# Hybrid decoder layer on 8 cores: TensorE turns the attention weights directly behind the scores, ahead of the woven matmuls

## The chip, the cores and the metric

The kernel runs as one program on the 8 NeuronCores of one Trainium2 chip. Each core computes 256 of the 2048 positions of the output, from its own rotated copy of the input; the cores exchange nothing. The metric is the device time in microseconds (us) of the slowest core. The kernel before takes 804.72 us (median of 3 runs, 803.29 to 805.97).

## The reference, cut to what matters

One layer: three causal mixers (stick-breaking attention, a gated linear recurrence, a short convolution) work on the same normalised input, each is projected to 1024 columns, the three are merged by sigmoid gates, projected once more and added to the input before a LayerNorm. The change lies in the attention:

```python
def _stick_breaking(q, k, v):                      # 8 heads x 64, blocks of 128 positions
    z = jnp.einsum('bthd,bshd->bhts', qf[:, t0:t1], kf[:, :t1]) * scale
    log_1m_beta = jnp.where(mask, -jax.nn.softplus(z), 0.0)
    log_surv = lax.cumsum(log_1m_beta, axis=3, reverse=True) - log_1m_beta
    a = jnp.where(mask, jnp.exp(jax.nn.log_sigmoid(z) + log_surv), 0.0)
    outs.append(jnp.einsum('bhts,bshd->bthd', a, vf[:, :t1]))
```

So a weight is sigmoid(z) times the product of 1 - sigmoid(z) over all later keys. The gates and projections that are woven between the attention's matmuls are

```python
    merged = (jax.nn.sigmoid(g_a) * (y_a @ w_branch[l, 0])
              + jax.nn.sigmoid(g_b) * (y_b @ w_branch[l, 1])
              + jax.nn.sigmoid(g_c) * (y_c.astype(dt) @ w_branch[l, 2]))
    y = (merged @ w_out[l]).astype(jnp.float32)
```

## The kernel before

There are three stages: `prefix` (keys, values and the recurrence's state for all positions), `mixers` (recurrence and convolution of the own positions) and `attention_and_output`. All products are made of three passes over a split of each float32 operand into a high and a low part (`three_passes`, L84). The change touches the last stage alone.

**Units.** The attention is cut into 64 units (`ATT`): head by head (8), in each head four blocks of 512 keys from the latest to the earliest, and in each block the two blocks of 128 own queries. A unit goes through five steps, each on its own engine:

1. `scores(u)`, TensorE: the scores of 128 queries against 512 (or 384) keys into the PSUM tile `c_z` (L1586, L1592, at a head's start also L1591).
2. `sigmoids(u)`, ScalarE: sigmoid(z) into `c_hit` (L1691) and sigmoid(-z) in place (L1693).
3. `scan(u)`, VectorE: the running product from the right into `c_left` (L1780).
4. `weights(u)`, GpSimd: `c_hit` times `c_left` (L1911), which completes the weights and raises `a_done`. A copy of one column (L1908) may go ahead of it.
5. `turn(u)`, TensorE: transposes `c_hit` in 3 or 4 pieces into the PSUM tile `c_t` (L1598). It waits for `a_done` of its unit. `high(u)` on ScalarE (L1699) and `low(u)` on VectorE (L1787) then split the turned weights into `c_aT_hi` and `c_aT_lo`, and `weighted_values` (L1612, eight matmuls into `c_o`) multiplies them by the values once for every two units. `fold_parts` (L1624) follows at each head's end.

**Slots.** Each engine runs a loop over slots n = 0, 1, 2, ... and the order of its work is written out by hand. In slot n TensorE issues `scores(n)`, then the woven steps of slot n, then `turn(n - 2)` (`LAG` is 2), and then, in every second slot, the weighted values of units n - 4 and n - 3. A woven step is three matmuls of 256 columns of the gate or branch products (L84 with `c_acc`); a slot of the first 64 has 3 or 4 of them, so 9 or 12 matmuls. ScalarE's order in slot n is `sigmoids(n)`, `high(n - 2)`, then what the woven steps ask of it: a split of weights into their high part (`w_hi`, L70) or the sigmoid of a gate (L1725). VectorE's is `scan(n)`, `low(n - 2)`, then its part (`w_lo`, L76, or a gated product). GpSimd's is `weights(n)`, then its part (`w_lo` of the second half of a weight unit, L76).

**What ties them.** Each engine takes its instructions in order and waits on semaphores: `turn(u)` on `a_done` of unit u and `lo_done` of unit u - 2, `scores(u)` on `scanned` of unit u - 2, `sigmoids(u)` on `turned` of unit u - 3 (there are three buffers of `c_hit`), `weighted_values` on `lo_done` of both units. `w` is one pair of weight buffers; DMAs fill `w_raw` from the queue of SyncE.

Of the kernel before, what the change touches and what calls it, by code (L numbers as in the profile page):

```python
# [60 lines left out]
def after(eng, sem, value):  # L61

    if value > 0:
        eng.wait_ge(sem, value)
# [1281 lines left out]
NA = len(ATT)  # L1346
LAG = 2
# [6 lines left out]
def keys_of(u):  # L1354

    _, j, b = ATT[u]
    return KC - OWN + (b + 1) * P if j == NKC - 1 else KC
# [39 lines left out]
def steps_until(n):  # L1397

    if n < NA:
        return BEFORE + (WOVEN - BEFORE) * (n + 1) // NA  # L1400
    if n < NA + TAIL:
        return WOVEN + (BRANCH_A - WOVEN) * (n + 1 - NA) // TAIL
    return min(NSTEPS, BRANCH_A + 8 * (n + 1 - NA - TAIL))
# [5 lines left out]
def steps_in(n):  # L1409
    return range(steps_until(n - 1) if n else 0, steps_until(n))  # L1410


def attention_and_output(nc, sem, g, w, par, x, w_all, scr, out):

    with ExitStack() as ctx:
# [86 lines left out]
        def branch(n):  # L1502

            i, _, pair, _ = BANKS[n]
            return (C_UNITS[i] - U_BRANCH) // 2, pair
# [72 lines left out]
        def _(pe):  # L1578
            def scores(u):
                hd, j, b = ATT[u]  # L1580
                width = keys_of(u)
                if u % PER_HEAD == 0 and hd:
                    pe.wait_ge(k_loaded[hd % 2], 32 * ((hd + 1) // 2))
                after(pe, scanned, u - 1)
                z, keys = z_ps[u % 2], k_hl[hd % 2][:, j * KC:j * KC + width]
                nc.tensor.matmul(z[:, 0:width], q_hl[:, hd, b * P:(b + 1) * P], keys, start=True, stop=False)  # L1586
                if j == NKC - 1:

                    if u == 0:
                        pe.wait_ge(later_made, 3)  # L1590
                    nc.tensor.matmul(z[:, width - P:width], ident_r[:], later[:], start=False, stop=False)  # L1591
                nc.tensor.matmul(z[:, 0:width], q_lh[:, hd, b * P:(b + 1) * P], keys, start=False, stop=True).then_inc(z_done, 1)  # L1592

            def turn(u):
                pe.wait_ge(a_done, u + 1)
                after(pe, lo_done, u - 1)
                for k in range(keys_of(u) // P):
                    mm = nc.tensor.transpose(t_ps[u % 2][:, k, :], hit[u % HITS][:, k * P:(k + 1) * P], ident[:])  # L1598
                mm.then_inc(turned, 1)

            def weighted_values(c):

                hd, j, _ = ATT[QBLK * c]
                pe.wait_ge(lo_done, QBLK * (c + 1))
                if j == NKC - 1:
                    if hd:
                        pe.wait_ge(v_loaded[hd % 2], 16 * ((hd + 1) // 2))
                    after(pe, o_copied, hd)
                for k in range(KC // P):
                    c0 = P if j == NKC - 1 and k == KC // P - 1 else 0  # L1610
                    for part in (aT_hi, aT_lo):
                        mm = nc.tensor.matmul(o_ps[:, c0:OWN], v_hl[hd % 2][:, j * KC // P + k, :], part[c % 2][:, k, c0:OWN],  # L1612
                                              start=j == NKC - 1 and k == 0 and part is aT_hi,
                                              stop=j == 0 and k == KC // P - 1 and part is aT_lo)
                mm.then_inc(av_done, 1)

            def fold_parts(hd):

                pe.wait_ge(o_copied, hd + 1)
                if hd == 0:  # L1620
                    pe.wait_ge(fold_made, 4)
                if hd % 2 == 0:
                    after(pe, ya_done, hd // 2)
                nc.tensor.matmul(y_ps[:], fold[:, hd % 2, :], o_hl[:], start=hd % 2 == 0, stop=hd % 2 == 1  # L1624
                                 ).then_inc(folded, 1)
# [41 lines left out]
            for n in range(SLOTS):  # L1667
                if n == 0:
                    for s in range(BEFORE):
                        step(s)  # L1670
                if n < NA:
                    scores(n)
                for s in steps_in(n):
                    if s >= BEFORE:
                        step(s)
                if 0 <= n - LAG < NA:
                    turn(n - LAG)
                v = n - LAG - 1
                if 0 <= v < NA and v % QBLK == QBLK - 1:
                    weighted_values(v // QBLK)  # L1680
                hd, u = divmod(n - PER_HEAD - LAG - 2, PER_HEAD)
                if u == 0 and 0 <= hd < HEADS:
                    fold_parts(hd)
# [330 lines left out]
```

## Time and profile before

| | |
|---|---|
| median of 3 runs | 804.72 us |
| profiled execution, time | 802.96 us |
| its span, from first to last instruction of the slowest core | 801.3 us |
| spans of the 8 cores | 791.1 to 801.3 us |
| mean granted TensorE clock of the cores | 0.983 to 0.991 |
| attention's slots in the slowest core (first scores to the last weighted values) | from 572.9 to 748 us |

A profile is of one execution, of the slowest core. Busy time is the union of an engine's instructions; matmuls overlap in it, since each is shown from its start to its modelled end, so what one costs in a dense row is the distance from its start to the next one's start. "PEld" is the loading of a matmul's stationary operand. A row of the timeline gives start, length, engine, line, operation, tiles, and, in brackets, how long the engine had been idle before it and what ended that; neighbours of one kind may be merged (x4).

### The profile page before, as it was taken

The numbers are of one execution on the slowest core, as the hardware profiler recorded it, in microseconds if no ns is written. First come the engines' busy times: TensorE is split into PE (matmuls) and PEld (weight loads), VectorE is DVE, ScalarE is ACT, GpSimd is POOL, SyncE is SP. The second block draws the span as 40 slices with busy tenths as digits, with TensorE's granted clock in tenths as the row PEclk, the third lists the DMA queues.
The fourth block names the chain that finished last, engine by engine and source line by source line (L and its number), as shares of the span: only waits on it lengthen the run. The fifth ranks groups of instructions, "written<-read, shape, count | busy, mean of one in ns | idle before, by whom it ended". The sixth has DMA issues, their size and how long they took to land. (4 is left out here: it accounts for less than half of the span.)

```text
span 801.3 us, 13563 instructions; the slowest of 8 cores (791.1 to 801.3 us)
## 1 busy us (share of the span) xinstructions
PE 747.6 (93%) x5476; PEld 702.0 (88%) x5476; DVE 444.6 (55%) x636; ACT 334.5 (42%) x549; POOL 224.3 (28%) x231
## 2 busy tenths in 40 slices
PE   3769999899999999999999899998899999999995
PEld 2557779899999889998899899998899999999995
DVE  5787463143234330023400189959687987898587
ACT  5465644222112131121311232444587777777441
POOL 0000021202102120011300355401376767697120
PEclk9999999999999999999999999999999999999998
DMA  8993643664423010010010558494477595683572
GB/s 252 329 310 90 157 124 120 198 212 146 169 80 93 1 60 7 1 66 1 16 51 2 161 158 222 125 246 143 133 182 191 144 231 147 185 214 103 158 198 118
DMA packets 52720, 111.01 MB, mean 139 GB/s; under 512 B 4913, under 2 KB 26417, under 8 KB 51634
## 3 DMA queue, kind: packets, MB, share of 16 engines
q1 hardware_dynamic: 38832, 90.22, 39.4%
q10 hardware_dynamic: 13826, 19.93, 8.1%
q8 instruction: 43, 0.70, 0.4%
q14 instruction: 19, 0.16, 0.1%
HBM read 89.16 MB, written 18.87 MB: 135 GB/s over the span
## 5 line engine op out<-in xcount | busy, mean ns | idle before, releaser
L84 PE MATMUL a_acc<-w_hi,a_hp_hi 128*128 128x256 f32 x448 | 129.6, 289 | 2.7 <-DVE a_ev L699 2.7
L84 PE MATMUL a_acc<-w_lo,a_hp_hi 128*128 128x256 f32 x448 | 127.2, 284 | 0.0
L84 PE MATMUL a_acc<-w_hi,a_hp_lo 128*128 128x256 f32 x448 | 127.2, 284 | 0.0
L76 POOL TENSOR_TENSOR w_lo<-w_raw,w_hi 128x1024 fp32r<-128x1024 f32 x25 | 61.1, 2443 | 170.3 <-ACT w_hi L70 170.3
L84 PE MATMUL a_acc<-a_hp_hi,w_hi 128*128 128x512 f32 (+1 forms) x256 | 99.1, 387 | 6.8 <-DVE a_hp_lo L684 6.5
L84 PE MATMUL a_acc<-a_hp_lo,w_hi 128*128 128x512 f32 (+1 forms) x256 | 95.0, 371 | 0.0
L84 PE MATMUL a_acc<-a_hp_hi,w_lo 128*128 128x512 f32 (+1 forms) x256 | 95.0, 371 | 0.0
L84 PEld LDWEIGHTS a_acc<-w_hi,a_hp_hi 128*128 128x128 f32 x448 | 85.5, 191 | 3.1 <-DVE a_ev L699 3.1
L1911 POOL TENSOR_TENSOR c_hit<-c_hit,c_left 128x512 f32<-128x512 f32 (+1 forms) x64 | 75.3, 1179 | 43.8 <-DVE c_left L1780 42.3
L84 PEld LDWEIGHTS a_acc<-w_lo,a_hp_hi 128*128 128x128 f32 x448 | 85.3, 190 | 0.0
L84 PEld LDWEIGHTS a_acc<-w_hi,a_hp_lo 128*128 128x128 f32 x448 | 85.2, 190 | 0.0
L84 PE MATMUL b_acc<-ho_hi,w_hi 128*128 128x256 f32 (+1 forms) x256 | 75.0, 293 | 4.9 <-DVE w_lo L76 2.9
L70 ACT ACTIVATE w_hi<-w_raw 128x1024 fp32r<-128x1024 f32 x66 | 67.7, 1054 | 27.0 <-PE b_acc L84 13.9
L84 PE MATMUL b_acc<-ho_hi,w_lo 128*128 128x256 f32 (+1 forms) x256 | 73.8, 288 | 0.0
L84 PE MATMUL b_acc<-ho_lo,w_hi 128*128 128x256 f32 (+1 forms) x256 | 73.5, 287 | 0.0
L1780 DVE TENSOR_TENSOR_SCAN c_left<-c_z,c_left,c_hit 128x512 f32<-128x512 f32 x48 | 61.4, 1279 | 20.3 <-ACT c_z L1693 15.4
L76 DVE TENSOR_TENSOR w_lo<-w_raw,w_hi 128x1024 fp32r<-128x1024 f32 x41 | 62.1, 1524 | 17.4 <-ACT w_hi L70 17.0
L84 PEld LDWEIGHTS a_acc<-a_hp_hi,w_hi 128*128 128x128 f32 x256 | 48.9, 191 | 15.4 <-DVE a_hp_lo L684 6.5
L804 DVE COPY state<-a_st 128x128 f32<-128x128 f32 x4 | 1.0, 286 | 103.6 <-PE a_st L370 103.6
L84 PE MATMUL c_acc<-ho_hi,w_hi 128*128 128x256 f32 x192 | 54.4, 283 | 2.4 <-PEq L1957 2.4
L84 PEld LDWEIGHTS a_acc<-a_hp_hi,w_lo 128*128 128x128 f32 x256 | 48.9, 191 | 8.7
L84 PEld LDWEIGHTS a_acc<-a_hp_lo,w_hi 128*128 128x128 f32 x256 | 49.1, 192 | 6.9
(262 smaller groups left out, 1886.8 us busy)
## 6 DMA issues: line engine op xcount, KB each, us to landing
w_raw<-in_w_all SPq DMA_DIRECT2D x66, 512.0 KB, 5.5
a_wm<-in_w_mod SPq DMA_DIRECT2D x16, 512.0 KB, 17.5
values<-a_ev ACTq DMA_DIRECT2D x32, 256.0 KB, 2.3
b_raw<-in_w_all SPq DMA_DIRECT2D x16, 512.0 KB, 4.2
a_arena<-in_x SPq DMA_DIRECT2D x12, 512.0 KB, 8.1
keys<-a_ev ACTq DMA_DIRECT2D x24, 256.0 KB, 3.8
a_arena<-in_w_mod SPq DMA_DIRECT2D x8, 512.0 KB, 5.1
k_hl<-keys SPq DMA_DIRECT2D x8, 512.0 KB, 8.1
```

Of the source, the lines that this page charges most:

```text
L70: return nc.scalar.activation(w["hi"][unit % 2][:, cols], w["raw"][place][:], ACT.Copy)
L76: return engine.tensor_tensor(w["lo"][unit % 2][:, cols], w["raw"][place][:], w["hi"][unit % 2][:, cols].bitcast(F32), ALU.subtract)
L84: mm = nc.tensor.matmul(out, a, b, start=start and n == 0, stop=stop and n == 2)
L804: nc.vector.tensor_copy(state[:, 2 * b + hd, :], st_ps[hd][:, 0:P]).then_inc(state_done, 1)
L1780: nc.vector.tensor_tensor_scan(to[:, 0:width][:, ::-1], miss[:, 0:width][:, ::-1], hit[u % HITS][:, 0:width][:, ::-1], start, ALU.mult, AL ...
L1911: nc.gpsimd.tensor_tensor(hit[u % HITS][:, 0:width], hit[u % HITS][:, 0:width], to[:, 1:width + 1], ALU.mult).then_inc(a_done, 1)
```

## The change

In each slot the transposes of unit n - 2 are issued directly behind the scores of unit n, and the woven steps behind the transposes. The order on all other engines is the same, as is the number of instructions on every engine.

```diff
                 if n < NA:
                     scores(n)
+                if 0 <= n - LAG < NA:
+                    turn(n - LAG)
                 for s in steps_in(n):
                     if s >= BEFORE:
                         step(s)
-                if 0 <= n - LAG < NA:
-                    turn(n - LAG)
                 v = n - LAG - 1
                 if 0 <= v < NA and v % QBLK == QBLK - 1:
                     weighted_values(v // QBLK)
```

TensorE's row in slot 57 before, from the last scores of unit 57 to the first of unit 58 (`c_z` holds scores, `c_acc` woven products, `c_t` the turned weights of unit 55):

```order
L1592 MATMUL c_z<-c_k_hl,q_lh 128x512
L84 MATMUL c_acc<-ho_hi,w_hi 128x256
L84 MATMUL c_acc<-ho_lo,w_hi 128x256
L84 MATMUL c_acc<-ho_hi,w_lo 128x256
L84 MATMUL c_acc<-ho_hi,w_hi 128x256
L84 MATMUL c_acc<-ho_lo,w_hi 128x256
L84 MATMUL c_acc<-ho_hi,w_lo 128x256
L84 MATMUL c_acc<-ho_hi,w_hi 128x256
L84 MATMUL c_acc<-ho_lo,w_hi 128x256
L84 MATMUL c_acc<-ho_hi,w_lo 128x256
L1598 MATMUL c_t<-ident,c_hit 128x128 x4
L1586 MATMUL c_z<-c_k_hl,q_hl 128x512
```

The same place now:

```order
L1592 MATMUL c_z<-c_k_hl,q_lh 128x512
L1598 MATMUL c_t<-ident,c_hit 128x128 x4
L84 MATMUL c_acc<-ho_hi,w_hi 128x256
L84 MATMUL c_acc<-ho_lo,w_hi 128x256
L84 MATMUL c_acc<-ho_hi,w_lo 128x256
L84 MATMUL c_acc<-ho_hi,w_hi 128x256
L84 MATMUL c_acc<-ho_lo,w_hi 128x256
L84 MATMUL c_acc<-ho_hi,w_lo 128x256
L84 MATMUL c_acc<-ho_hi,w_hi 128x256
L84 MATMUL c_acc<-ho_lo,w_hi 128x256
L84 MATMUL c_acc<-ho_hi,w_lo 128x256
L1586 MATMUL c_z<-c_k_hl,q_hl 128x512
```

The four transposes have moved ahead of nine woven matmuls.

TensorE's row in slot 20 before, a slot with weighted values (`c_o`), which here follow the turn of unit 18 and need units 16 and 17:

```order
L1586 MATMUL c_z<-k_hl,q_hl 128x512
L1592 MATMUL c_z<-k_hl,q_lh 128x512
L84 MATMUL c_acc<-y_bc,w_hi 128x256 x2
L84 MATMUL c_acc<-y_bc,w_lo 128x256
L84 MATMUL c_acc<-y_bc,w_hi 128x256 x2
L84 MATMUL c_acc<-y_bc,w_lo 128x256
L84 MATMUL c_acc<-y_bc,w_hi 128x256 x2
L84 MATMUL c_acc<-y_bc,w_lo 128x256
L1598 MATMUL c_t<-ident,c_hit 128x128 x4
L1612 MATMUL c_o<-c_aT_hi,v_hl 128x256
```

The same place now:

```order
L1586 MATMUL c_z<-k_hl,q_hl 128x512
L1592 MATMUL c_z<-k_hl,q_lh 128x512
L1598 MATMUL c_t<-ident,c_hit 128x128 x4
L84 MATMUL c_acc<-y_bc,w_hi 128x256 x2
L84 MATMUL c_acc<-y_bc,w_lo 128x256
L84 MATMUL c_acc<-y_bc,w_hi 128x256 x2
L84 MATMUL c_acc<-y_bc,w_lo 128x256
L84 MATMUL c_acc<-y_bc,w_hi 128x256 x2
L84 MATMUL c_acc<-y_bc,w_lo 128x256
L1612 MATMUL c_o<-c_aT_hi,v_hl 128x256
```

The weighted values now follow the woven matmuls; between the scores of the slot and the weighted values stands the same work as before.

## Rows read from the trace of the kernel before

**Rows 1.** The page: busy us, share of the span and instructions of each engine.

```profile
PE 747.6 (93%) x5476; PEld 702.0 (88%) x5476; DVE 444.6 (55%) x636; ACT 334.5 (42%) x549; POOL 224.3 (28%) x231
```

**Rows 2.** Busy us of PE, PEld, DVE, ACT, POOL; clock, DMA share, GB/s.

```profile
572.00:757.00 185.00, 182.81 (x1415) 175.18 (x1414) 148.46 (x159) 136.90 (x245) 128.49 (x133) 1.00 0.67 177
```

**Rows 3.** Who waited for whom, 572 to 750 us: total us, times, longest.

```profile
ACT c_aT_hi L1699 <- PE c_t L1598: 24.4, 41, 3.2
...
PEld c_o L1612 <- DVE c_aT_lo L1787: 3.9, 8, 1.0
...
PE c_o L1612 <- DVE c_aT_lo L1787: 2.1, 4, 0.8
...
PEld c_t L1598 <- POOL c_hit L1911: 0.2, 1, 0.2
```

**Rows 4.** Timeline of PE in slot 32: first step, turn of unit 30, what follows.

```profile
655.41 0.28 PE L84 MATMUL c_acc<-ho_hi,w_hi 128*128 128x256 f32 x1
...
656.48 0.60 PE L1598 MATMUL c_t<-ident,c_hit 128*128 128x128 f32 x4
656.83 0.36 PE L1612 MATMUL c_o<-c_aT_hi,c_v_hl 128*128 128x256 f32 x1
```

**Rows 5.** Timeline of POOL, the products of units 29 and 30.

```profile
651.03 1.10 POOL L1911 TENSOR_TENSOR c_hit<-c_hit,c_left 128x512 f32<-128x512 f32 x1 [0.71 <-DVE c_left L1780]
652.09 2.39 POOL L76 TENSOR_TENSOR w_lo<-w_raw,w_hi 128x1024 fp32r<-128x1024 f32 x1
...
654.68 1.29 POOL L1911 TENSOR_TENSOR c_hit<-c_hit,c_left 128x512 f32<-128x512 f32 x1
```

**Rows 6.** Groups of POOL by line, 572 to 750 us.

```profile
L76 POOL TENSOR_TENSOR w_lo<-w_raw,w_hi 128x1024 fp32r<-128x1024 f32 x13 | 31.2, 2399 | 1.2 <-ACT w_hi L70 1.2
```

**Rows 7.** Timeline of POOL, the product of unit 59.

```profile
729.64 2.38 POOL L76 TENSOR_TENSOR w_lo<-w_raw,w_hi 128x1024 fp32r<-128x1024 f32 x1
...
732.23 1.28 POOL L1911 TENSOR_TENSOR c_hit<-c_hit,c_left 128x512 f32<-128x512 f32 x1
```

**Rows 8.** Timeline of PE in slot 61: first step, turn of unit 59, next scores.

```profile
732.45 0.28 PE L84 MATMUL c_acc<-ho_hi,w_hi 128*128 128x256 f32 x1
...
733.57 0.66 PE L1598 MATMUL c_t<-ident,c_hit 128*128 128x128 f32 x4
733.98 0.48 PE L1586 MATMUL c_z<-c_k_hl,q_hl 128*128 128x512 f32 x1
```

**Rows 9.** Timeline of PE and POOL, unit 1, the first of the short turns.

```profile
578.44 0.28 PE L84 MATMUL c_acc<-ho_hi,w_hi 128*128 128x256 f32 x1
...
579.86 0.60 PE L1598 MATMUL c_t<-ident,c_hit 128*128 128x128 f32 x4
...
577.66 1.09 POOL L1911 TENSOR_TENSOR c_hit<-c_hit,c_left 128x512 f32<-128x512 f32 x1 [1.18 <-DVE c_left L1780]
```

**Rows 10.** Timeline of PE, slot 20, then slot 65, a turn between woven matmuls.

```profile
623.81 0.60 PE L1598 MATMUL c_t<-ident,c_hit 128*128 128x128 f32 x4
625.18 0.39 PE L1612 MATMUL c_o<-c_aT_hi,v_hl 128*128 128x256 f32 x1 [0.77 <-DVE c_aT_lo L1787]
...
744.93 0.60 PE L1598 MATMUL c_t<-ident,c_hit 128*128 128x128 f32 x4
745.28 0.37 PE L84 MATMUL c_acc<-ho_hi,w_hi 128*128 128x256 f32 x1
745.48 0.28 PE L84 MATMUL c_acc<-ho_lo,w_hi 128*128 128x256 f32 x1
```

**Rows 11.** Timeline of PE in slot 64: the last large stall.

```profile
741.09 0.60 PE L1598 MATMUL c_t<-ident,c_hit 128*128 128x128 f32 x4
742.09 0.38 PE L1612 MATMUL c_o<-c_aT_hi,c_v_hl 128*128 128x256 f32 x1 [0.40 <-DVE c_aT_lo L1787]
```

**Rows 12.** Timeline of DVE, two of its own `w_lo` splits.

```profile
621.20 2.15 DVE L76 TENSOR_TENSOR w_lo<-w_raw,w_hi 128x1024 fp32r<-128x1024 f32 x1
...
711.77 1.21 DVE L76 TENSOR_TENSOR w_lo<-w_raw,w_hi 128x1024 fp32r<-128x1024 f32 x1
```

## The prediction, on record before the changed kernel ran

> **What bounds the kernel now.** I first read the page's busy times: TensorE is busy for 93% of the span, no other engine for more than 55% [rows 1]. The view by windows says the same of the stage that the change touches: of 185 us PE is busy for 182.8, VectorE for 148.5, ScalarE for 136.9, GpSimd for 128.5, at a granted clock of 1.00, the 2.4 GHz level [rows 2]. So whatever TensorE waits there is added to the time one for one, and whatever it no longer waits is taken off. The view of waits then says for what it waits: for the low parts ahead of the weighted values (3.9 us on the weight loads, 2.1 us on the matmuls, partly the same time) and almost never for the weights ahead of a turn (0.2 us, once) [rows 3]. The turn is thus asked for late enough today. ScalarE on the other hand waits 24.4 us for turns in 41 places [rows 3]; that idle time costs nothing by itself. The rest is a question of how late: by how much each turn starts after its weights are done.
>
> **The margin of a turn, and what the move takes from it.** In slot 32 the first woven matmul starts at 655.41 and the turn of unit 30 at 656.48 [rows 4]. The nine matmuls between cost 1.07 us (twelve in every fourth slot, 1.42 us), and by just so much the turn will be asked for earlier. GpSimd's product for unit 30 runs from 654.68 to 655.97 [rows 5], so the margin is 656.48 - 655.97 = 0.51 us. Moved up, the turn is asked for at 655.41, and the weights come 0.56 us later. With the 0.06 us that pass between the end of a product and the start of a turn that waits for it (below), TensorE stands for 0.62 us, and the nine woven matmuls behind the turn, which need nothing of it, stand with it.
>
> Why this unit is short: GpSimd does the product of unit 29, then 2.39 us of a `w_lo` split, and only then the product of unit 30 [rows 5]. There are 13 such splits in the stage, 31.2 us [rows 6], and GpSimd hardly waits ahead of them (1.2 us in all), so an earlier turn does not bring them forward.
>
> The tightest case is unit 59: a split from 729.64, then the product until 732.23 + 1.28 = 733.51 [rows 7], and the turn at 733.57 [rows 8]. That gives the 0.06 us, and a margin of nothing: woven matmuls from 732.45, turn at 733.57, so the move makes TensorE stand for 1.12 us. Units 15 and 55 are like it (margin 0.06 each).
>
> I took the same difference for all 64 units, product's end to turn's start. 21 are shorter than the woven matmuls ahead of the turn plus 0.06; the first is unit 1 (577.66 + 1.09 = 578.75 against 579.86, margin 1.11, woven matmuls 1.42 from 578.44, short by 0.37) [rows 9], the last but one unit 59. The shortfalls in us, by unit: 1: 0.37; 4, 5, 6: 0.67, 1.03, 0.17; 10: 0.60; 14, 15: 0.51, 1.22; 20: 0.62; 28, 30: 0.07, 0.62; 38, 40: 0.51, 0.86; 44: 0.61; 49, 50, 52: 0.18, 0.60, 0.45; 54, 55: 0.66, 1.06; 58, 59, 60: 0.75, 1.12, 0.35. Together 13.0 us.
>
> They aren't all paid. When TensorE stands at the turn of unit u, the scores of units u + 1 and u + 2 have been issued already and their sigmoids, scans and products go on. The wait is a present to the next two turns; from the third on everything has shifted alike. So from each shortfall I take off the waits of the two units before it. What is left: 1: 0.37; 4, 5: 0.67, 0.35; 10: 0.60; 14, 15: 0.51, 0.71; 20: 0.62; 28, 30: 0.07, 0.55; 38, 40: 0.51, 0.35; 44: 0.61; 49, 50, 52: 0.18, 0.42, 0.03; 54, 55: 0.63, 0.43; 58, 59: 0.75, 0.38. **The new waits are 8.7 us**, in 19 places.
>
> **The restart.** After a turn that had to wait the next matmul starts 733.98 - 733.57 = 0.41 us behind it [rows 8], after one that didn't 656.83 - 656.48 = 0.35 us [rows 4]. That is 0.05 us more, 19 times: +0.9 us.
>
> **The change of neighbours.** Woven matmuls now follow the transposes; the trace has this once: turn at 744.93, matmuls at 745.28 and 745.48 [rows 10], so 0.35 and then 0.20 us, where a woven matmul otherwise costs 0.12. With weighted values or scores behind the turn the first distance is the same 0.35 [rows 4]; the longer second one is there too today. That transposes follow scores does not occur before. They cost 0.11 us each behind woven matmuls, so over 64 turns a change of a tenth of a turn's 0.35 us would be 2 us either way; I take nothing, as the scores ahead are longer and hide the weight load better.
>
> **What the move gives back.** The weighted values of slot 20 start 1.37 us after the turn [rows 10] instead of 0.35, so 1.0 us is lost there. Such losses come in ten places: slot 20 and its like in slot 42 about 1.0 each, 0.65 in slot 64 (742.09 - 741.09 - 0.35 [rows 11]), two of about 0.4, and five of 0.1 to 0.2. Together 4.1 us. The order does not change what lies between scores and weighted values, but the new waits lengthen that stretch of TensorE's time while VectorE works on. Where a new wait stands in the same or the preceding slots the loss is gone. The two large ones have another origin: in slot 20 VectorE's `w_lo` takes 2.15 us from 621.20, against 1.21 for the same shape elsewhere [rows 12], and turns 17 and 18 have no new wait to cover it. I keep 0.8 of the 4.1 and credit 3.3 us. Earlier turns also let ScalarE copy earlier, so that its `w_hi` splits delay the next sigmoids by up to 0.4 us less; where GpSimd's own split is last, which is the rule among the short units, this brings nothing. I credit 0.3.
>
> The 2.15 us overlap a GpSimd product. The Trainium skill, "GPSIMD Engine Reference", section 1, says that GpSimd's SBUF interfaces are shared with VectorE and contend with instructions that read two SBUF inputs, as this one does; the trace agrees, 2.15 against 1.21. By that rule the shift of TensorE's times against the two engines can make or unmake such meetings, about 0.9 us each on the scan's chain; the sum above takes their number as unchanged.
>
> **Sum.** 8.7 + 0.9 - 3.3 - 0.3 = +6.0 us. The profiled execution took 802.96 us (span 801.3), so 809.0 of its own; the median of before lies 1.8 us above it, and 804.7 + 6.0 = 810.7 is the forecast.
>
> **Rivals.**
> - *Every shortfall is paid.* If GpSimd's splits move with the slots, so that the wait is no present to later turns, the new waits are 13.0 instead of 8.7, with 0.9 for restarts and 2 given back: +11.9, 816.6 us. For it: GpSimd takes its work strictly in order and waits for little at the splits [rows 6]. Against: its total is 128.5 of 185 us [rows 2], so it has time to catch up.
> - *The waits are half as long.* Half of 8.7 is 4.4, and with 0.9 and -4.1 it is +1.2: 805.9 us, no change that can be measured (0.3%, 2.4 us, is about what a measurement of this kernel tells from none). This needs the products to end about 0.3 us earlier in the short units, through ScalarE, which idles 24.4 us for turns [rows 3] and would start its copies about 1 us earlier. Against it stands the GpSimd split.
> - *Faster.* The same mechanism from the point where the products of the short units end 0.5 us or more earlier: then only seven or eight waits of 0.1 to 0.25 us remain, 1.2 us, and with 0.4 for restarts and all 4.1 given back it is -2.5: 802.2 us. It decides in the 13 places behind GpSimd's splits, where GpSimd would have to wait for ScalarE's `w_hi`; it does so for 1.2 us in all [rows 6].
> - *The clock falls.* New waits are followed by transposes. If the granted clock went to 1.2 GHz after each, a slot of 2.6 us would last twice as long, 19 x 2.6 = +49 us, 860 us. In the trace the 1.37 us from a turn through a stall in slot 20 [rows 10] left the clock at 1.00 [rows 2], and no new wait is longer than 0.8. The Trainium skill, "TensorE: Matmul & The Clock Gate", Part 4, says that transposes do not count as busy time for the clock gate as other matmuls do; no row here shows a fall from it.
>
> **Chances and range.** Forecast 0.78, own range +3 to +9, 807.7 to 813.7. Every shortfall paid 0.10, half waits 0.08, faster 0.03, clock 0.01. So slower by over 0.3%: 0.78 + 0.10 + 0.01 = 0.89; within: 0.08; faster: 0.03. The range that should hold 8 in 10 is 806.7 to 814.2, a little wider than the forecast's own for the unknown neighbour cost and the scatter of the median.
>
> **What would show it.** In the profile after, waits of PE or PEld for `c_hit` L1911 ahead of `c_t` L1598 should appear, some 8 to 10 us where 0.2 stood, about 20 times, most just behind a GpSimd `w_lo`; those for `c_aT_lo` ahead of `c_o` should fall to a quarter. The attention's slots (572.9 to 748 us now, in the table) should grow by 5 to 7 us with the rest unchanged, ScalarE's 24.4 us for turns should fall by far more than half, and the order of the other engines' rows should be as it was. It is wrong if the stage doesn't grow: then the products ended earlier, to be seen in the distance from `w_lo` to the product on GpSimd.

## The result, and the profile after

The changed kernel takes 813.03 us (median of five runs, 808.97 to 820.96), the kernel before beside it 805.97 us. The medians are 7.1 us apart. The ratio, estimated from all the runs, is 1.0102 with a 95% interval of 1.0063 to 1.0141, which is +8.2 us [5.1, 11.4]. The forecast was 810.7 us, +6.0, a ratio of 1.0074. It is slower, as the likeliest case said, and the forecast's size lies inside the interval of the measurement.

The page of after, first section (slowest core, span 811.3 us; busy us, share, instructions), against [rows 1]: every engine does the same work, in a longer span.

```profile
PE 754.1 (93%) x5476; PEld 701.8 (86%) x5476; DVE 444.1 (55%) x636; ACT 334.7 (41%) x549; POOL 227.1 (28%) x231
```

The waits of core 0 in the attention's slots of after, 568 to 748 us (who waited for whom: total us, times, longest us), against [rows 3]:

```profile
POOL c_hit L1911 <- DVE c_left L1780: 49.0, 39, 3.1
ACT c_hit L1691 <- PE c_z L1592: 43.8, 48, 3.1
...
PEld c_t L1598 <- POOL c_hit L1911: 11.9, 20, 1.0
PE c_t L1598 <- POOL c_hit L1911: 4.8, 14, 0.6
...
ACT c_aT_hi L1699 <- PE c_t L1598: 2.8, 2, 2.6
...
PEld c_o L1612 <- DVE c_aT_lo L1787: 0.8, 2, 0.4
```

Three of the four things to look for are here. TensorE waits for the weights ahead of a turn (`c_t` for `c_hit`) in 20 places, where it did so once. Its wait ahead of the weighted values has fallen from 3.9 to 0.8 us on the weight loads. ScalarE waits 2.8 us for turns in place of 24.4. The 11.9 us on the loads of the stationary operand aren't TensorE's loss: part of such a wait lies under the matmul ahead, which is still running, and the matmuls' own rows show 4.8 us. What is lost is read from the starts of matmuls, as in the prediction: each turn's start less its normal distance behind the scores. That distance is 0.23 us, and 0.28 in the second slot of a head, where three scores matmuls stand; before, the woven matmul stood at the same distances. On core 0, 18 of the 64 turns start later than that, together by **7.6 us**.

The tightest unit, 59, in TensorE's timeline of after (start, length, engine, line, operation, tiles; in brackets the idle time ahead and what ended it), and then GpSimd's:

```profile
732.19 0.58 PE L1586 MATMUL c_z<-c_k_hl,q_hl 128*128 128x512 f32 x1
732.61 0.40 PE L1592 MATMUL c_z<-c_k_hl,q_lh 128*128 128x512 f32 x1
733.28 0.65 PE L1598 MATMUL c_t<-ident,c_hit 128*128 128x128 f32 x4 [0.27 <-POOL c_hit L1911]
733.69 0.36 PE L84 MATMUL c_acc<-ho_hi,w_hi 128*128 128x256 f32 x1
733.89 0.28 PE L84 MATMUL c_acc<-ho_lo,w_hi 128*128 128x256 f32 x1
```

```profile
729.35 2.38 POOL L76 TENSOR_TENSOR w_lo<-w_raw,w_hi 128x1024 fp32r<-128x1024 f32 x1
731.68 0.19 POOL L1908 COPY c_left<-c_left 128x1 f32<-128x1 f32 x1
731.94 1.28 POOL L1911 TENSOR_TENSOR c_hit<-c_hit,c_left 128x512 f32<-128x512 f32 x1
```

The product ends at 731.94 + 1.28 = 733.22, the turn starts 0.06 later, at 733.28, as in [rows 7, 8]. Without the wait it would have started 0.23 us behind the second scores, at 732.84: 0.44 us lost. The next matmul starts 733.69 - 733.28 = 0.41 us behind the turn.

**How much the stage grew.** From the start of the first scores to the start of the last matmul of the weighted values it took 175.2 us before (median of the eight cores, 175.0 to 175.9) and takes 180.4 now (180.2 to 181.5): **+5.2 us**. The two ends on core 0, by tile (line, engine, operation, tiles, count, shortest/median/longest ns, first and last start):

```profile
L1586 PE MATMUL c_z<-k_hl,q_hl x32: 336/397/580, 568.1 to 715.4; 128*128 128x512 f32 x28, 128*128 128x384 f32 x4
...
L1612 PE MATMUL c_o<-c_aT_lo,c_v_hl x64: 273/280/286, 599.7 to 748.2; 128*128 128x256 f32 x60, 128*128 128x128 f32 x4
```

The granted clock there is 1.00 as in [rows 2] (columns: busy us of PE, PEld, DVE, ACT, POOL with counts, clock, DMA share, GB/s):

```profile
568.00:748.00 180.00, 174.73 (x1331) 161.37 (x1331) 144.13 (x155) 133.66 (x240) 124.57 (x132) 1.00 0.66 171
```

**The other 3 us of +8.2.** The median span of the eight cores went from 796.5 to 803.5 us between the two profiled executions, +7.0: 5.2 in the stage, and 1.1 because the stage began later (median 569.1 for 568.1 us; single cores scatter from 561 to 574). The slowest core of after has one more loss, far behind the stage. TensorE's timeline of core 5, then ScalarE's, and the core's windows:

```profile
788.76 0.28 PE L84 MATMUL c_acc<-w_hi,y_bc 128*128 128x256 f32 x1
791.87 0.55 PE L84 MATMUL c_acc<-w_hi,y_bc 128*128 128x256 f32 x1 [2.83 <-issue]
```

```profile
789.45 1.06 ACT L70 ACTIVATE w_hi<-c_gates 128x1024 fp32r<-128x1024 f32 x1 [6.95 <-DMA c_gates<-in_w_all]
```

```profile
782.00:792.00 10.00, 7.17 (x60) 6.99 (x58) 7.58 (x14) 2.82 (x4) 0.00 (x0) 0.95 0.85 207
792.00:797.00 5.00, 5.00 (x24) 5.00 (x25) 2.29 (x4) 1.07 (x1) 0.00 (x0) 0.50 0.02 7
792.00:802.00 10.00, 10.00 (x63) 10.00 (x64) 6.75 (x13) 1.27 (x2) 0.00 (x0) 0.71 0.01 4
802.00:812.00 10.00, 1.32 (x12) 1.11 (x10) 5.57 (x13) 0.20 (x1) 0.00 (x0) 0.81 0.26 105
```

TensorE stands for 2.83 us. Its own row names nothing that ended this, but ScalarE's does: it had waited 6.95 us for a load of raw weights (into the tile of `c_gates`, which is free by then), VectorE's low part started behind it at 790.54, and TensorE behind that. At the same place the other seven cores, and all of before, stand for 0.65 to 0.75 us. The granted clock then is 0.50, the 1.2 GHz level, until about 798. This core's last part takes 58.1 us in place of 53.3 on the other seven, and on all of before. No instruction of that part was moved. I take the 5.2 us for the effect of the change; the rest is within the measurement's interval, and no run shows that the change makes it.

### The profile page after: what moved, and what is told of

It is laid out like the page before. It is cut to its first block and busy times, and to the rows that moved or that the text cites. A ratio compares the mean times of both kernels' runs of the same rounds, so it can differ in the third digit from the quotient of the medians.

```text
span 811.3 us, 13563 instructions; the slowest of 8 cores (794.7 to 811.3 us)
## 1 busy us (share of the span) xinstructions
PE 754.1 (93%) x5476; PEld 701.8 (86%) x5476; DVE 444.1 (55%) x636; ACT 334.7 (41%) x549; POOL 227.1 (28%) x231
## 5 line engine op out<-in xcount | busy, mean ns | idle before, releaser
L84 PE MATMUL c_acc<-ho_hi,w_hi 128*128 128x256 f32 x192 | 58.6, 305 | 2.4 <-PEq L1957 2.4
```

The lines of the kernel that those rows point to most:

```text
L84: mm = nc.tensor.matmul(out, a, b, start=start and n == 0, stop=stop and n == 2)
```

## Experiments

Two theories stood against each other. **Margin**: a turn waits for GpSimd's product, by as much as its shortfall. The place of the transposes costs nothing, so putting them a little later, or making GpSimd's product earlier, takes the 5.2 us away again. **Place**: transposes between scores and woven matmuls cost something themselves, in each of 64 slots. All times below are the stretch of the stage as defined above, median of the eight cores of one profiled execution, with its range; the totals follow together at the end. "c_t" is what TensorE lost ahead of turns, "c_o" ahead of weighted values, read from the starts and counting only what is over 0.13 us in one place (so a little less than the 7.6 us above): 0.2 and 3.9 before, 7.4 and 0.7 after.

### One and two woven steps ahead of the turn

```diff
+                woven = [s for s in steps_in(n) if s >= BEFORE]
+                for s in woven[:1]:          # [:2] in the second kernel
+                    step(s)
                 if 0 <= n - LAG < NA:
                     turn(n - LAG)
-                for s in steps_in(n):
-                    if s >= BEFORE:
-                        step(s)
+                for s in woven[1:]:
+                    step(s)
```

> Edit: one woven step is issued between the scores and the turn, the other two or three behind the turn. Measure: the stretch of TensorE from the first scores to the last weighted values, 175.1 us before and 180.2 us in the changed kernel on cores without a disturbance. Margin theory (a turn waits where its weights come later than the new place, and the wait is a present to the next two turns): taking the same shortfalls with the turn moved by one step less leaves 4.6 us of new waits in 16 places instead of 8.6 in 19, and the low-part waits ahead of the weighted values stay covered (0.7 us), so 176.5 to 177 us for the stretch and +1.5 to +2 us in time. Rival (what costs is transposes standing between scores and woven matmuls, at each of the 64 turns alike): the transposes now stand between woven matmuls as they never cost anything before, so the stretch falls back to 175 us.

> Edit: two woven steps between the scores and the turn, one (in every fourth slot two) behind it. Margin theory: shortfalls with 0.36 us (0.71 us) moved leave 1.5 us of new waits in 6 places; these cover part of the 3.9 us that TensorE lost ahead of the weighted values, some 2 us, so 174.0 to 175.0 us for the stretch: no worse than before, perhaps 0.5 us better. Rival (each turn's new place costs the same, 5.1 us by 64): 175.1 if between woven matmuls is free, 180 if not.

One step (three matmuls, 0.36 us): 176.8 us (176.7 to 177.1), c_t 4.0, c_o 0.7. Two steps: 174.5 us (174.4 to 175.6), c_t 1.6, c_o 1.4. Each step put ahead takes 3.6 and 2.3 us off the stage, and with two the stage is 0.7 us shorter than before. Core 3's waits, first with one, then with two steps ahead:

```profile
PEld c_t L1598 <- POOL c_hit L1913: 4.8, 13, 0.8
...
PEld c_o L1612 <- DVE c_aT_lo L1789: 1.1, 3, 0.5
```

```profile
PEld c_o L1612 <- DVE c_aT_lo L1789: 2.6, 5, 1.1
PEld c_t L1598 <- POOL c_hit L1913: 1.8, 5, 0.6
```

The wait ahead of turns shrinks with the distance (7.4, 4.0 and 1.6 us), and the wait ahead of the weighted values grows once little of it is left (0.7, 0.7 and 1.4 us): what the prediction called giving back is the same time seen from the other end.

### GpSimd's split left out

```diff
-                split_low(raw_of(i), 1, i, 1, nc.gpsimd).then_inc(w_lo_done[1], 1)
+                cols = slice(PIECE, PIECE + (PIECE if i == 1 else 32))
+                nc.gpsimd.tensor_tensor(w["lo"][i % 2][:, cols], raw_of(i)["raw"][1][:, 0:PIECE if i == 1 else 32],
+                                        w["hi"][i % 2][:, cols].bitcast(F32), ALU.subtract).then_inc(w_lo_done[1], 1)
```

Both kernels compute, in all splits but the first, only 32 of the 1024 columns of GpSimd's low parts, and leave the rest out; their time is read as that of the waits alone. Such a split takes 0.25 us.

> Edit to the changed kernel: GpSimd's w_lo splits of the woven weights work on 32 columns instead of 1024 (the rest of the low part is left out, so the gates' products lack a part; every wait and every other instruction is as before, and the buffers of the weight loads come free earlier, not later). Margin theory: nearly all short turns stand behind such a split, so the waits ahead of turns fall from 8 to 1 to 3 us and the stretch from first scores to last weighted values from 180.2 to 172.5 to 174.5 us, below the 175.1 of before. Rival (the place between scores and woven matmuls costs by itself, or sigmoids and scan alone are too slow for it): 179 to 180 us.

> The same 32 columns in the kernel before. Margin theory: its turns had margin for the split, so the stretch stays at 174.8 to 175.3 us; the waits of 3.9 us ahead of the weighted values may change by some tenths, since one GpSimd split fewer meets VectorE's own. Rival (GpSimd's split costs the old order too): 172 to 173 us, and then the gain in the other run is no sign for the new order.

With the turn directly behind the scores: 174.5 us (174.4 to 178.6), c_t 1.9 in 5 places, c_o 1.1. With the turn where it was before: 176.2 us (175.2 to 181.0), c_t none, c_o 4.4 to 7.6. The second was expected at 174.8 to 175.3, and only the three cores on which ScalarE never waited for a load are near it (175.2, 175.2 and 175.4). The five others show one wait each, of 1.2 to 3.3 us, as here on core 3 of this second kernel:

```profile
PEld c_o L1612 <- DVE c_aT_lo L1787: 5.8, 9, 1.6
...
ACT w_hi L70 <- DMA w_raw<-in_w_all: 1.5, 1, 1.5
```

Before has no such wait on any core, but it is no mark of this edit: after has one on two cores (2.3 and 1.2 us; the first is the core with 181.5), and each later kernel on some. Those that cost TensorE most stand in slots 33 and 34. The pair decides between the theories all the same: the turn stands directly behind the scores in all 64 slots of the first kernel, and with the 2.4 us of GpSimd's split gone the stage is 5.9 us shorter than after's and no longer than before's. So the place of the transposes costs nothing that can be seen; most of what they wait for is the split ahead of the product. The 1.9 us that are left on core 0 stand at units 1, 14, 38, 52 and 58 (0.35, 0.47, 0.49, 0.17 and 0.45), none of which has a GpSimd split directly ahead of its product.

### GpSimd's split in two halves

```diff
                         if s == UNIT_START[i] + 6 and i + 1 < LATE:
-                            split(i + 1)
+                            split(i + 1, 0)      # columns 0 to 511
+                        if s == UNIT_START[i] + 10 and i + 1 < LATE:
+                            split(i + 1, 1)      # columns 512 to 1023
```

The second half stands four woven steps later, so that a product can be done between the two; it alone raises the semaphore for which TensorE and the next load wait. It was put into before and into after, and, with the second half three steps later, into the kernel with two steps ahead of the turn.

> Edit to the kernel before: GpSimd's w_lo split of 1024 columns (2.4 us, 13 times in the stage) is made as two instructions of 512 columns, the second four woven steps later, so that one product of attention weights stands between them. Both theories: the old order has margin enough, so nothing changes: stretch 174.9 to 175.3 us, time within 0.3% of before.

> Edit to the changed kernel: the same two halves. Margin theory: the short turns stand behind a whole split; with halves the product comes up to 1.2 us earlier there, so the waits ahead of turns fall from about 8 us to 2 to 4 us while the waits ahead of the weighted values stay near 0.7 to 1.3 us: stretch 173 to 175.5 us, time from -2 to +0.5 us against before. Rival (the new place costs by itself, through the neighbours or because the chain of sigmoids and scan is too long for it, not through GpSimd's split): stretch stays at 179 to 180 us, time +5.

> Edit to the changed kernel: two woven steps between scores and turn, and GpSimd's split in two instructions of 512 columns, the second three woven steps after the first (not four, which brought the next load of raw weights too late: ScalarE waited 2.9 to 3.5 us for it). Margin theory: waits ahead of turns near 0.3 us, ahead of the weighted values 1.4 to 2.5, stretch 173 to 174.5 us if the loads come in time, 175 to 176 if ScalarE still waits 2 us or more for them.

In before it cost 3.0 us where nothing was expected: 178.2 us (176.9 to 180.5), c_o 5.5 to 7.5. Core 3's waits:

```profile
PEld c_o L1612 <- DVE c_aT_lo L1787: 6.7, 10, 1.4
...
ACT w_hi L70 <- DMA w_raw<-in_w_all: 2.9, 3, 1.3
```

All eight cores show that second row, with 1.5 to 3.9 us in two to five places, and before on none. The raw weights' buffer comes free only when the second half has read it, so the next load starts later and ScalarE, which splits its part first, stands for it; VectorE's low parts are late behind ScalarE. The link from buffer to load is read from the code and fits these rows; no run varied it by itself. Slot by slot the 3.0 us are of three kinds. On all eight cores ScalarE waits 0.8 to 1.6 us for the load in slot 59, and TensorE loses 0.9 to 1.8 us ahead of the weighted values of slot 60. On all eight a woven matmul of slot 52 waits 0.5 us for GpSimd's second half itself. And on five cores 0.9 to 2.2 us are lost in slot 34 behind the load that comes late on single cores of the other kernels too; that part isn't shown to be the work of the halves. In after the halves did what they were made for, c_t 2.2 to 3.2 in place of 7.4, and lost part of it to late loads: 176.9 us (175.6 to 177.6), where at most 175.5 was expected. With two steps ahead: 174.7 us (173.4 to 178.2), c_t 1.0, c_o 1.2 to 4.0, no better than without the halves. The theory of margins passed here; my expectation missed what a slower release sets off.

### The short turns kept where they were

```diff
+SHORT = (4, 5, 10, 14, 15, 20, 30, 38, 40, 44, 50, 54, 55, 58, 59)
...
+                ahead = len(woven) if n - LAG in SHORT else 0      # 2 in the second kernel
+                for s in woven[:ahead]:
+                    step(s)
                 if 0 <= n - LAG < NA:
                     turn(n - LAG)
+                for s in woven[ahead:]:
+                    step(s)
```

> Edit to the changed kernel: the 15 turns that stood or nearly stood behind a GpSimd split (units 4, 5, 10, 14, 15, 20, 30, 38, 40, 44, 50, 54, 55, 58, 59) keep their old place behind the woven steps; the other 49 stand directly behind the scores. Nothing is left out and no other engine's order changes. Margin theory: the waits ahead of turns fall from 8 us to 0.5 to 2 us (unit 1 keeps its 0.34), those ahead of the weighted values are 1.5 to 3 us, so the stretch is 173.5 to 175.2 us. Rival (each early turn costs its share of the 5.1 us): 49 of 64 turns are still early, so 179.0 us.

> The same 15 turns in their old place, the others behind two woven steps: the version that should be the best of all. Margin theory: waits ahead of turns 0 to 0.3 us, ahead of the weighted values 2.5 to 3.5 us, stretch 172.8 to 174.4 us, 0.7 to 2 us below before, which is 0.1 to 0.25% of the time and hardly to be told by the total. Rival: as two steps for all, 174.4 us.

With 49 turns directly behind the scores and these 15 at the old place: 175.3 us (175.2 to 176.8), c_t 1.3, c_o 2.2. The 15 are those whose shortfall the prediction put at 0.5 us or more, and its list holds: they carry nearly all of the 5.2 us. The other 49 moves add 1.1 us of waits ahead of turns and give back 1.7 ahead of the weighted values, so they cost next to nothing in sum (the stage is 0.1 us longer than before, and 0.1 above what was expected). Core 0's waits in this kernel:

```profile
ACT c_aT_hi L1703 <- PE c_t L1599: 10.5, 16, 2.7
PEld c_t L1599 <- POOL c_hit L1915: 2.9, 7, 0.6
...
PEld c_o L1613 <- DVE c_aT_lo L1791: 2.5, 5, 1.0
```

With two steps ahead in the other 49 slots: 174.1 us (174.0 to 177.8), c_t 0.2, c_o 2.5, the shortest stage of all, 1.1 us under before.

### The totals

| kernel | stage, us | total against before, ratio [95%] |
|---|---|---|
| after | 180.4 | 1.0102 [1.0063, 1.0141] |
| one step ahead | 176.8 | 1.0023 [0.9974, 1.0072] |
| two steps ahead | 174.5 | 1.0002 [0.9953, 1.0052] |
| before, halves | 178.2 | 1.0026 [0.9972, 1.0080] |
| after, halves | 176.9 | 1.0039 [0.9995, 1.0084] |
| two steps, halves | 174.7 | 0.9988 [0.9945, 1.0031] |
| short turns kept | 175.3 | 0.9972 [0.9928, 1.0016] |
| two steps, short turns kept | 174.1 | 0.9984 [0.9932, 1.0036] |

The two kernels with the split left out had one run each (805.69 and 804.2 us beside 803.4). Only after's interval excludes 1. About 1 us is to be had from the place of the turns, by the stage, and a total that scatters by half a per cent doesn't show it: none of these is shown to beat before.

## Why the prediction was right, and where it missed

**The bound and the margin.** TensorE's stage grew by what it waited, on all eight cores (by 4.6 to 6.0 us). A turn started 0.06 us behind its product where it waited, as read from [rows 7, 8].

**The new waits: 8.7 us forecast, 7.6 measured.** Unit by unit on core 0:

| unit | 1 | 4 | 5 | 10 | 14 | 15 | 20 | 28 | 30 | 38 | 40 | 44 | 49 | 50 | 52 | 54 | 55 | 58 | 59 |
|---|---|---|---|---|---|---|---|---|---|---|---|---|---|---|---|---|---|---|---|
| forecast | 0.37 | 0.67 | 0.35 | 0.60 | 0.51 | 0.71 | 0.62 | 0.07 | 0.55 | 0.51 | 0.35 | 0.61 | 0.18 | 0.42 | 0.03 | 0.63 | 0.43 | 0.75 | 0.38 |
| measured | 0.35 | 0.06 | 0.68 | 0.58 | 0.47 | 0.74 | 0.59 | 0.08 | 0.46 | 0.48 | 0.30 | 0.59 | 0.37 | 0.34 | 0 | 0.62 | 0.35 | 0.06 | 0.44 |

Had every shortfall been paid it would have been 13.0: that rival fell, and so did the two that had products come earlier at large (4.4 and 1.2 us).

**Two units missed clean: 4 (0.67 forecast, 0.06 measured) and 58 (0.75, 0.06)**, and unit 5, behind 4, paid 0.68 in place of 0.35. Two steps of the prediction failed there. One is "a present to the next two turns; from the third on everything has shifted alike". The other is the single credit of 0.3 for ScalarE's earlier copies. In both units the last work ahead of the product is a `w_lo` split of VectorE, which stands ahead of the unit's scan and behind the scan of the unit before. VectorE's timeline around unit 4, first before, then after:

```profile
582.07 1.96 DVE L76 TENSOR_TENSOR w_lo<-w_raw,w_hi 128x1024 fp32r<-128x1024 f32 x1
583.96 1.27 DVE L1780 TENSOR_TENSOR_SCAN c_left<-c_z,c_left,c_hit 128x512 f32<-128x512 f32 x1
```

```profile
576.76 2.02 DVE L76 TENSOR_TENSOR w_lo<-w_raw,w_hi 128x1024 fp32r<-128x1024 f32 x1
578.70 1.27 DVE L1780 TENSOR_TENSOR_SCAN c_left<-c_z,c_left,c_hit 128x512 f32<-128x512 f32 x1
```

The scores of unit 4 started at 580.21 before and at 575.85 after, so the scan came 3.75 us behind them before and 2.85 after. Of these 0.9 us about 0.4 is the wait of unit 1: its turn stands in slot 3, behind the scores of unit 3 and ahead of those of unit 4, and makes that slot 2.73 us long in place of 2.32. Unit 3's sigmoids and scan run on meanwhile, and unit 4's split and scan hang on them, so the present reaches the third unit. The other 0.5 is ScalarE, whose copy of a turn had stood ahead of unit 3's sigmoids and was out of the way.

Unit 58 shows the two parts apart. In after the turn of unit 55 waits in slot 57, and slot 57 takes 2.48 us in place of 2.03. In the kernel with the turn behind the scores and GpSimd's split left out unit 55 has nothing to wait for, slot 57 takes 2.08 us, the scan of unit 58 comes 5.39 us behind the scores of unit 57 as in after (5.70 before), and the wait is back. TensorE's timeline: unit 55 in after, then unit 58 in the kernel with the split left out:

```profile
722.22 0.66 PE L1598 MATMUL c_t<-ident,c_hit 128*128 128x128 f32 x4 [0.19 <-POOL c_hit L1911]
```

```profile
725.72 0.66 PE L1598 MATMUL c_t<-ident,c_hit 128*128 128x128 f32 x4 [0.29 <-POOL c_hit L1911]
```

By the starts that second wait is 0.45 us, where after has 0.06. So of unit 58's 0.75 us some 0.3 came from ScalarE and some 0.4 from the wait three units earlier. Units 14, 28 and 38 have a VectorE split last as well, and paid what was forecast: no turn waits three units before them, and the scan ahead of their split waits in both kernels for sigmoids that wait for the scores. So it doesn't move with the turn. For unit 14, in after:

```profile
602.82 1.28 DVE L1780 TENSOR_TENSOR_SCAN c_left<-c_z,c_left,c_hit 128x512 f32<-128x512 f32 x1 [2.11 <-ACT c_z L1693]
```

The places behind GpSimd's splits paid in full, as the prediction said of them (unit 49 paid 0.2 us more, which stays open).

**The restart.** A turn that waited was followed 0.41 us later by the next matmul, another 0.355 (turns of four pieces). 18 turns waited in after and 3 had before (units 15, 55 and 59), so 15 more: 0.055 x 15 = 0.8 us, for 0.05 x 19 = 0.9.

**The neighbours: nothing forecast, nothing measured.** Transposes start 0.23 us behind the last scores matmul (0.28 in the second slot of a head), as a woven matmul did, and woven matmuls start 0.35 and then 0.20 us behind a turn, as in [rows 10].

**What is given back: 3.3 us forecast, 3.2 measured** (c_o from 3.9 to 0.7). The prediction left 0.8 us in slot 20 and its like, which it calls slot 42 and which is slot 44 in the trace (688.84 us), since no new wait covers turns 17 and 18. In after slot 20 keeps 0.4 us and slot 44 0.1, and 0.3 stay at 638.5, where 0.4 was lost before. So the size was right and its places only in part: slot 20 gained 0.6 us from VectorE's split, which starts 1.6 us ahead of the slot's scores in after (618.03 and 619.64) and had started 1.0 ahead of them before (621.20 [rows 12] and 622.20). What is left of its stall, in TensorE's timeline of after:

```profile
620.11 0.60 PE L1598 MATMUL c_t<-ident,c_hit 128*128 128x128 f32 x4
...
622.00 0.39 PE L1612 MATMUL c_o<-c_aT_hi,v_hl 128*128 128x256 f32 x1 [0.23 <-DVE c_aT_lo L1787]
```

**Contention.** VectorE's split in that slot took 2.14 us again beside a GpSimd product. The Trainium skill, "GPSIMD Engine Reference", section 1, says that GpSimd shares its SBUF interfaces with VectorE and contends with instructions that read two SBUF inputs; both traces agree. The prediction read the 1.21 us of [rows 12] as the split without a meeting, but it meets one too. On core 0 all 12 of VectorE's splits in the stage do in both kernels, so their number did not change. In 11 of the 12 the product is already running, and the split ends 1.08 us behind the product's end, wherever it started. In the twelfth they start together, the split takes 1.21 us, and it is the product that is long, where all others take up to 1.30 us. GpSimd's timeline of before, beside the split at 711.77:

```profile
711.76 2.19 POOL L1911 TENSOR_TENSOR c_hit<-c_hit,c_left 128x512 f32<-128x512 f32 x1
```

**The clock.** It stayed at 1.00 through 15 waits of up to 0.6 us idle, each followed by transposes, and the rival of 860 us fell. The Trainium skill, "TensorE: Matmul & The Clock Gate", Part 4, says that transposes do not count as busy time for the clock gate as other matmuls do; in this stage no fall from it is to be seen.

**The sum.** 7.6 of waits, less 0.2 that before had, 0.8 for restarts and -3.2 make +5.0, and the stage shows +5.2 (5.1 on core 0, from which the terms are). The forecast was +6.0; the term that was too large is the new waits, by the two units above. The total's +8.2 is 3 us above the stage; it holds scatter ahead of the stage and one stall behind it, for which the prediction had no term.

## What to carry to other kernels

When an instruction that waits is moved up in an engine's queue, its cost is read per place: the work it is moved past, less the margin it had, and less what earlier waits have given it. The list of the few short places is worth more than the mean, since keeping only those back undoes the loss. For each short place follow the chain ahead of the product back to what releases it. A split on the producer's own queue (GpSimd's here) doesn't move with the consumer. A chain that goes back through another engine's queue gains from every wait that stands behind the start of that chain, even three units back, and from the copies that the move takes out of the way; one whose last wait is for the scores gains nothing. And before splitting a long instruction to let another pass, ask whose buffer it releases.

## What the runs showed of the hardware that was not expected

- Half of GpSimd's split (512 of 1024 columns) took 1.29 us, the whole 2.39 to 2.40: halving costs some 0.2 us, little beside the late loads that it set off.
- One gap of 2.83 us on TensorE left the granted clock at 0.50 until about 798 us, and matmuls that had started every 0.12 us then started every 0.21. In the stage, the six idle gaps of 1.9 to 3.1 us (all in slot 34, on single cores of five of the experiments, behind late loads) each went with 3.4 or 6.8 us at 0.50; that is part of the longest stages, such as the 181.0 us above. No shorter gap did (up to 1.6 us, those of the turns among them). The core with 181.0 us, where the gap of 3.1 us ends at 656.2 (columns as above):

```profile
655.00:670.00 15.00, 13.79 (x87) 13.30 (x88) 9.29 (x12) 9.47 (x18) 6.70 (x11) 0.77 0.52 144
```

- A GpSimd copy of one column that meets VectorE's two-input split takes 1.18 us, where it takes 0.18 otherwise, and ends with the split: 7 times in either kernel. With the products above, the two engines take turns here rather than both slowing down. In after, with the split at 576.76 to 578.78:

```profile
577.64 1.18 POOL L1908 COPY c_left<-c_left 128x1 f32<-128x1 f32 x1
...
584.80 0.18 POOL L1908 COPY c_left<-c_left 128x1 f32<-128x1 f32 x1
```
